# Feature blocks of a two-block transformer forward pass: a chunk worked off by output bank instead of by k-tile

## The chip, the cores and the metric

The kernel runs on one core of one Trainium2 chip. The metric is the device time of one execution in microseconds. Three runs of the kernel before gave 2224.47, 2224.82 and 2226.2 us; the median is 2224.82 us. The engines named here are PE (matmul; PEld is its weight load, which overlaps it), DVE, ACT, POOL and SP, which issues most DMAs.

## The reference

256 tokens of width 2048 pass through two blocks; everything is float32.

```python
# first block
hn = rms_norm(h, mix_norm);  proj = hn @ w_in                 # q, k, v, forget gates, recurrence inputs and gates
att_out = forgetting_attention(q, k, v, log_f)                # 8 heads
rnn_out = gelu(proj[COL_RG:]) * rg_lru(causal_depthwise_conv(proj[COL_RX:COL_RG]))
h = h + concat([att_out, rnn_out]) @ w_out
h = h + hierarchical_moe(rms_norm(h, ffn_norm))               # 32 experts, two per token
h = h + sigmoid(rms_norm(h, ple_norm) @ w_ple_gate) * (p @ w_ple_up)
# second block
qa..vc = split(rms_norm(x, g_mix) @ w_in_2)                   # three kinds of attention, 16 heads
x = x + concat([diff_attention, moba_attention, dilated_attention]) @ w_out_2
x = x + memory_cross_attention(rms_norm(x, g_cross), rms_norm(mem, g_mem))
g, u = split(rms_norm(x, g_ffn) @ w_up)                       # 2048 -> 2 * 5632
x = x + (silu(conv(g)) * u) @ w_down
return rms_norm(x, g_final)
```

What matters for the change are the products of activations with big weight matrices whose result is wanted with features on the partitions: the queries and keys and the recurrence inputs of `w_in`, part of `w_in_2`, the memory's keys and queries, and the whole of `w_up`.

## The kernel before

**Three products for one.** A float32 product is made of three products of a rounded type: each operand x is split into a high part and the rest (xh, xl; whi, wlo), and xh·whi + xl·whi + xh·wlo is summed. The weights come from HBM by SP in chunks of 128 x 1024 numbers into a ring of eight buffers (`raw`). ACT rounds a chunk to `whi` (L1460), DVE subtracts and writes `wlo` over the raw numbers (L1973), and PE waits for `lo_ready` (in `chunk`) before it uses a chunk. The last matmul on a chunk raises `chunk_used`, on which the next load into that buffer and the rounding wait.

**Feature blocks.** For a block of 256 output features, `features` takes one of the two accumulators `acc[b]`, each 1024 float32 columns on 128 partitions, two banks of 512. A bank holds 128 output features (`ct` is 0 or 1): its first 256 columns collect xh·whi for the 256 tokens, its last 256 columns collect xl·whi and xh·wlo. A chunk of `feature_chunk` holds four k-tiles (128 input features each) of 256 output features; four chunks make the 2048 inputs. For one k-tile and one bank there are two matmuls. The long one (L738) has a 128 x 128 piece of `whi` as its weights and streams two strips of 256 columns, xh and xl of that k-tile (`ahl[:, :, k, :]`), into all 512 columns. The short one (L741) has the same piece of `wlo` as its weights and streams xh alone into the last 256 columns. Each matmul has its own weight load. When a block is done, DVE adds the two halves of each bank (L2044), scales (L2046) and frees the accumulator with `acc_free`.

**Wide features.** `wide_features` makes two feature blocks at once from chunks of two k-tiles by 512 output features; `half(w, c, b)` is a chunk's work for one accumulator. It is called three times, for the first block of each projection behind a norm, where the norm's transposes stand between its chunks.

**Where they stand.** `features` and `feature_chunk` make the first projections, run in the gaps of both attentions (`rg_blocks`, `projections`), and make the up projection behind its wide start: one call, and then a loop of ten steps of two calls, until about 1975 us. PE's order is written out by hand. The products whose result is wanted with tokens on the partitions (`token_chunk`, `three`, L717) stream weights of 512 columns and are not touched; neither is the expert part (L1162, L1242).

Of the kernel before, what the change touches and what calls it, by code (L numbers as in the profile page):

```python
# [27 lines left out]
P = 128  # L28
S = 256
TT = S // P  # L30
D = 2048
KT = D // P
# [92 lines left out]
def program(nc, I, out):  # L125
    ctx = ExitStack()
    with ctx:
# [577 lines left out]
        def _(pe):  # L705
            n, bl = Count(), Count()
# [3 lines left out]
            def three(o, wh, wl, ah_, al_, first, last, weights_stationary):  # L710

                pairs = ((wh, ah_), (wh, al_), (wl, ah_))
                if not weights_stationary:
                    pairs = ((wh, ah_), (wl, ah_), (wh, al_))
                for j, (w, a) in enumerate(pairs):
                    lhsT, rhs = (w, a) if weights_stationary else (a, w)
                    mm = pe.matmul(o, lhsT, rhs, start=first and j == 0, stop=last and j == 2, skip_group_check=True)  # L717
                return mm

            def take():  # L720

                b = bl.n % 2
                if bl.i is not None or bl.n >= 2:
                    pe.wait_ge(acc_free[b], bl.at(0, 2))
                bl.n += 1
                return acc[b]

            def chunk(k=2):

                pe.wait_ge(lo_ready, n.at(1))  # L730
                s = n.n % RING
                n.n += 1
                return tuple(w[:, s, :].rearrange("p (k n) -> p k n", k=k) for w in (whi, wlo))

            def both_terms(out, wh, wl, ahl, k, first, last, tiles):

                for ct in range(tiles):
                    pe.matmul(out(ct).rearrange("p (m n) -> p m n", m=2), wh[:, ct * P:ct * P + P], ahl[:, :, k, :], start=first,  # L738
                              stop=False, skip_group_check=True)
                for ct in range(tiles):  # L740
                    mm = pe.matmul(out(ct)[:, S:2 * S], wl[:, ct * P:ct * P + P], ahl[:, 0, k, :], start=False, stop=last,  # L741
                                   skip_group_check=True)
                return mm

            def feature_chunk(o, ahl, c):

                wh, wl = chunk(4)
                for k in range(4):
                    mm = both_terms(lambda ct: o[:, ct * 2 * S:(ct + 1) * 2 * S], wh[:, k, :], wl[:, k, :], ahl, 4 * c + k,
                                    c == 0 and k == 0, c == KT // 4 - 1 and k == 3, 2)  # L750
                mm.then_inc(chunk_used, 1)

            def features(ahl, before=None):

                for b in range(2):
                    o = take()
                    for c in range(KT // 4):
                        if before:
                            before(KT // 4 * b + c)
                        feature_chunk(o, ahl, c)  # L760

            def wide_features(ahl, before, first=0):

                o = [take()]

                def half(w, c, b):

                    f = slice(b * 256, b * 256 + 256)
                    for k in range(2):
                        mm = both_terms(lambda ct: o[b][:, ct * 2 * S:(ct + 1) * 2 * S], w[0][:, k, f], w[1][:, k, f], ahl, 2 * c + k,  # L770
                                        c == 0 and k == 0, c == KT // 2 - 1 and k == 1, 2)
                    return mm

                ahead = []
                for c in range(first):
                    before(c)
                    ahead.append((c, chunk()))
                    half(ahead[-1][1], c, 0)
                o.append(take())
                for c, w in ahead:  # L780
                    half(w, c, 1).then_inc(chunk_used, 1)
                for c in range(first, KT // 2 - 2):
                    before(c)
                    w = chunk()
                    half(w, c, 0)
                    half(w, c, 1).then_inc(chunk_used, 1)
                last = []
                for c in range(KT // 2 - 2, KT // 2):
                    before(c)
                    last.append((c, chunk()))  # L790
                for c, w in last:
                    mm = half(w, c, 0)
                mm.then_inc(half_done, 1)
                for c, w in last:
                    half(w, c, 1).then_inc(chunk_used, 1)
# [163 lines left out]
            for t in range(RNN_T):  # L959
                if t >= 2:  # L960
# [3 lines left out]
                          skip_group_check=True).then_inc(gate_mm, 1)  # L964
# [8 lines left out]
            for k in range(KT):  # L973
                mm = three(tp[0][:, 0:S], f_hi[:, k * 8:k * 8 + P], f_lo[:, k * 8:k * 8 + P], xh[:, k, :], xl[:, k, :],
                           k == 0, k == KT - 1, True)
# [50 lines left out]
            def rg_blocks(s, half):  # L1026

                for _ in range(FILL1[s] - 1 if half else 1):
                    c = rg.n % 4
                    if c == 0:  # L1030
                        rg_out.append(take())
                    feature_chunk(rg_out[-1], xhl, c)
                    rg.n += 1
# [33 lines left out]
            for k in range(KT):  # L1067
                if k % 2 == 0:
                    before(k // 2)
                w = slice(k * N_ROUTER, k * N_ROUTER + P)  # L1070
                mm = three(ps[0][:, 0:S], rt_hi[:, w], rt_lo[:, w], xh[:, k, :], xl[:, k, :], k == 0, k == KT - 1, True)
            mm.then_inc(rt_mm, 1)
            pe.wait_ge(rt_copy, 1)
            for t in range(TT):
                mm = pe.transpose(ps[1][:, t * P:t * P + P], lgT[:, t * P:t * P + P], ident[:, :])
            mm.then_inc(rt_tp, 1)

            def embedding(k):
# [12 lines left out]
                      skip_group_check=True).then_inc(rank_mm, 1)  # L1091
# [232 lines left out]
            def projections(count):  # L1324

                for _ in range(count):
                    i = n.n - n2
                    if i >= END2[-1]:
                        mixed_chunk(i - END2[-1])
                        continue  # L1330
                    b = bl.n - at2 - 1
                    if b < 0 or i == END2[b]:
                        out_2[:] = [take()]
                        b += 1
                    c = i - (END2[b - 1] if b else 0)
                    if BLOCKS2[b][0] == QK:
                        feature_chunk(out_2[0], xhl, c)
                    else:
                        token_chunk(out_2[0], current, c)
                    if n.n - n2 == END2[-1]:  # L1340
                        out_2.clear()
# [1669 lines left out]
```

## Time and profile before

| | |
|---|---|
| median of three runs | 2224.82 us (2224.47 to 2226.2) |
| span of the profiled execution | 2226.0 us |
| PE busy | 2156.0 us, 97% |
| DVE, ACT busy | 1316.3 us (59%), 900.9 us (40%) |
| long matmuls of feature blocks, L738 on xhl | 2496, mean 398 ns, 790.6 us |
| short matmuls of feature blocks, L741 on xhl | 2496, mean 278 ns, 490.8 us |
| mean granted clock of PE | 0.997 |

The profiled execution's own time is known by its span alone; the runs are other executions. Matmuls are pipelined, so the time of one matmul in the table is longer than the distance between the starts of two, and the times of two neighbours overlap: what a matmul adds to the time is read from starts. Line numbers are those of the kernel before; in the changed kernel L738 is L739 and L741 is L742.

### The profile page before, as it was taken

How to read it: one execution, taken by the hardware profiler on the slowest of the kernel's cores; microseconds unless marked ns; L12 is line 12 of the kernel's file. 1: busy time of each engine (PE TensorE's matmuls, PEld its weight loads, DVE VectorE, ACT ScalarE, POOL GpSimd, SP SyncE). 2: the span in 40 equal slices, each digit the busy share in tenths (PEclk: the TensorE clock that was granted, in tenths of full speed). 3: DMA queues.
4: the chain of work that ended last, by engine and by line, in shares of the span. 5: the costliest groups of instructions: out<-in, count | busy, mean ns of one | idle time of the engine just before them, and what ended most of it. 6: DMA issues, size and time to landing. Idle time of an engine off the chain costs nothing.

```text
span 2226.0 us, 31963 instructions
## 1 busy us (share of the span) xinstructions
PE 2156.0 (97%) x12035; PEld 1698.3 (76%) x12035; DVE 1316.3 (59%) x1788; ACT 900.9 (40%) x1188; POOL 15.7 (1%) x30
## 2 busy tenths in 40 slices
PE   9999999999889888999999999999999999999998
PEld 8887888655445444888888888888888888888886
DVE  7798566432222223766667665777777777764453
ACT  4564455411111112554435454554434343433342
POOL 1000000000000000000000000000000000000000
PEclk9999999999999999999999999999999999999999
DMA  7765466899999998556654555546666665666664
GB/s 252 214 204 152 133 186 207 319 421 420 420 422 421 421 421 336 178 173 218 211 173 162 162 157 185 169 152 190 189 188 188 188 188 188 188 209 191 196 191 131
DMA packets 283328, 518.39 MB, mean 233 GB/s; under 512 B 22048, under 2 KB 194128, under 8 KB 258512
## 3 DMA queue, kind: packets, MB, share of 16 engines
q1 hardware_dynamic: 280416, 505.50, 66.2%
q0 software_dynamic: 2800, 11.34, 1.5%
q8 instruction: 77, 1.26, 0.2%
q14 instruction: 35, 0.29, 0.0%
HBM read 514.63 MB, written 5.27 MB: 234 GB/s over the span
## 4 chain that ended last, share of the span: by engine, by line
PE 81%; DMA 11%; DVE 5%; ACT 2%; issue 1%; SPq 0%; DVEq 0%; ACTq 0%
PE acc L717 29%; PE acc L738 25%; PE acc L741 12%; DMA mw<-in_w_expert_up 7%; PE ps L1162 5%; PE acc L1242 3%; DMA mw<-in_w_expert_gate 2%; DVE wlo L1973 2%; DMA mw_late<-in_w_expert_up 2%; PE tp L826 1%; PE ps L894 1%; PE tp L1120 1%; PE tp L1110 0%; PE tp L909 0%; PE ps L841 0%
## 5 line engine op out<-in xcount | busy, mean ns | idle before, releaser
L1973 DVE TENSOR_TENSOR wlo<-raw,whi 128x1024 fp32r<-128x1024 f32 x572 | 675.9, 1220 | 209.5 <-ACT whi L1460 205.3
L738 PE MATMUL acc<-xhl,whi 128*128 128x512 f32 x2496 | 790.6, 398 | 1.6 <-DVE wlo L1973 0.7
L1460 ACT ACTIVATE whi<-raw 128x1024 fp32r<-128x1024 f32 x572 | 582.0, 1054 | 350.1 <-DMA raw<-in_w_down 132.1
L741 PEld LDWEIGHTS acc<-xhl,wlo 128*128 128x128 f32 x2496 | 468.9, 188 | 110.8
L741 PE MATMUL acc<-xhl,wlo 128*128 128x256 f32 x2496 | 490.8, 278 | 0.0
L738 PEld LDWEIGHTS acc<-xhl,whi 128*128 128x128 f32 x2496 | 381.4, 189 | 5.8 <-issue 3.0
L1162 PE MATMUL ps<-mw,xg_turn 128*64 128x256 f32 x1536 | 177.2, 384 | 29.3 <-DMA mw<-in_w_expert_gate 22.6
L1162 PEld LDWEIGHTS ps<-mw,xg_turn 128*64 128x64 f32 x1536 | 111.3, 138 | 98.7 <-issue 27.9
L717 PE MATMUL acc<-whi,xhl 128*128 128x512 f32 x480 | 155.9, 395 | 0.0
L717 PE MATMUL acc<-whi,ah 128*128 128x512 f32 x336 | 130.7, 389 | 0.0
L717 PE MATMUL acc<-wlo,ah 128*128 128x512 f32 x336 | 130.7, 389 | 0.0
L717 PE MATMUL acc<-whi,al 128*128 128x512 f32 x336 | 130.7, 389 | 0.0
L2570 DVE TENSOR_TENSOR h<-tp,h 128x512 f32<-128x512 f32 x75 | 50.2, 686 | 100.5 <-PE tp L1121 100.5
L717 PEld LDWEIGHTS acc<-whi,xhl 128*128 128x128 f32 x480 | 90.1, 188 | 21.3 <-issue 2.9
L2591 DVE SCALAR_TENSOR_TENSOR yl<-acc,w_slot,yh 128x1024 fp32r<-128x1024 f32 x30 | 37.1, 1279 | 116.0 <-ACT yh L1734 116.0
L1800 ACT ACTIVATE sg<-ps 128x256 f32<-128x256 f32 x16 | 6.2, 385 | 234.4 <-PE ps L1162 229.3
L717 PE MATMUL acc<-wlo,xhl 128*128 128x512 f32 x240 | 93.5, 390 | 0.0
L1242 PE MATMUL acc<-mw,hid_t 128*64 128x512 f32 x400 | 89.4, 596 | 0.5 <-ACT hid_t L1741 0.5
L717 PE MATMUL acc<-whi,phl 128*128 128x512 f32 x256 | 81.7, 394 | 2.1 <-DVE phl L2063 2.1
L717 PE MATMUL acc<-whi,qkr 128*128 128x512 f32 x256 | 83.0, 396 | 0.0
L1537 ACT ACTIVATE e<-sneg,stat 128x256 f32<-128x256 f32 (+1 forms) x56 | 25.5, 456 | 141.8 <-DVE stat L2130 141.8
L1924 ACT ACTIVATE ah<-af 128x512 f32 (+1 forms) x21 | 13.3, 632 | 171.3 <-DVE af L2874 171.3
(457 smaller groups left out, 2394.9 us busy)
## 6 DMA issues: line engine op xcount, KB each, us to landing
raw<-in_w_in SPq DMA_DIRECT2D x352, 256.0 KB, 3.0
raw<-in_w_up SPq DMA_DIRECT2D x352, 256.0 KB, 2.9
mw<-in_w_expert_up SPq DMA_DIRECT2D x52, 1024.0 KB, 16.5
mw<-in_w_expert_gate SPq DMA_DIRECT2D x50, 1024.0 KB, 17.4
mw<-in_w_expert_down SPq DMA_DIRECT2D x48, 1024.0 KB, 17.7
raw<-in_w_down SPq DMA_DIRECT2D x176, 256.0 KB, 3.3
raw<-in_w_out SPq DMA_DIRECT2D x128, 256.0 KB, 3.1
raw<-in_w_ple_gate SPq DMA_DIRECT2D x64, 256.0 KB, 3.3
```

The source lines that it names most:

```text
L717: mm = pe.matmul(o, lhsT, rhs, start=first and j == 0, stop=last and j == 2, skip_group_check=True)
L738: pe.matmul(out(ct).rearrange("p (m n) -> p m n", m=2), wh[:, ct * P:ct * P + P], ahl[:, :, k, :], start=first, stop=False, skip_group_che ...
L741: mm = pe.matmul(out(ct)[:, S:2 * S], wl[:, ct * P:ct * P + P], ahl[:, 0, k, :], start=False, stop=last, skip_group_check=True)
L826: mm = pe.transpose(tp[g % 2][:, j * S + t * P:j * S + t * P + P], src[:, t, f], ident[:, :])
L894: mm = pe.matmul(o[:, c0:c1], q[:, t * P:t * P + P], k[:, 0:w], start=True, stop=scores_extra is None, skip_group_check=True)
L1162: mm = pe.matmul((up_out(g) if c // 2 else ps[0][:, 0:256])[r, :], x_e, w[:, 2 * e + k // 4, k % 4 * 256:(k % 4 + 1) * 256], start=c % 2 = ...
L1242: mm = pe.matmul(acc[c][r, n5], hid_t[:, j, r], w[:, 2 * e + c, n5], start=j == 0, stop=j == 1, skip_group_check=True)
L1460: act.activation(whi[:, m % RING, :], raw[:, m % RING, :], ACT.Copy).then_inc(hi_ready, 1)
L1537: o = act.activation(dst[:, c0:c1], sneg[:, m % 2, c0:c1], ACT.Exp, bias=stat[:, m % 2, t:t + 1], scale=-1.0, accum_out=stat[:, m % 2, 2 + ...
L1973: dve.tensor_tensor(wlo[:, m % RING, :], raw[:, m % RING, :], whi[:, m % RING, :], ALU.subtract).then_inc(lo_ready, 1)
L2570: dve.tensor_tensor(hh, slots_tp[b][:, :], hh, ALU.add).then_inc(t_read[b], 1)
L2591: dve.scalar_tensor_tensor(yl[:, cs], acc[b][:, :], w_slot[:, g:g + 1], yh[:, cs], ALU.mult, ALU.subtract).then_inc(y_ready, 1)
```

## The change

`both_terms` made the matmuls of one k-tile for both banks: long, long, short, short. It now makes those of all k-tiles of a chunk, one bank at a time: all longs of the first bank, all its shorts, then the same for the second bank. `feature_chunk` hands it four k-tiles, `half` two.

```diff
-            def both_terms(out, wh, wl, ahl, k, first, last, tiles):
+            def both_terms(out, wh, wl, ahl, k0, ks, first, last, tiles):
 
                 for ct in range(tiles):
-                    pe.matmul(out(ct).rearrange("p (m n) -> p m n", m=2), wh[:, ct * P:ct * P + P], ahl[:, :, k, :], start=first,
-                              stop=False, skip_group_check=True)
-                for ct in range(tiles):
-                    mm = pe.matmul(out(ct)[:, S:2 * S], wl[:, ct * P:ct * P + P], ahl[:, 0, k, :], start=False, stop=last,
-                                   skip_group_check=True)
+                    for k in range(ks):
+                        pe.matmul(out(ct).rearrange("p (m n) -> p m n", m=2), wh[:, k, ct * P:ct * P + P], ahl[:, :, k0 + k, :],
+                                  start=first and k == 0, stop=False, skip_group_check=True)
+                    for k in range(ks):
+                        mm = pe.matmul(out(ct)[:, S:2 * S], wl[:, k, ct * P:ct * P + P], ahl[:, 0, k0 + k, :], start=False,
+                                       stop=last and k == ks - 1, skip_group_check=True)
                 return mm
...
                 wh, wl = chunk(4)
-                for k in range(4):
-                    mm = both_terms(lambda ct: o[:, ct * 2 * S:(ct + 1) * 2 * S], wh[:, k, :], wl[:, k, :], ahl, 4 * c + k,
-                                    c == 0 and k == 0, c == KT // 4 - 1 and k == 3, 2)
+                mm = both_terms(lambda ct: o[:, ct * 2 * S:(ct + 1) * 2 * S], wh, wl, ahl, 4 * c, 4, c == 0, c == KT // 4 - 1, 2)
                 mm.then_inc(chunk_used, 1)
...
                     f = slice(b * 256, b * 256 + 256)
-                    for k in range(2):
-                        mm = both_terms(lambda ct: o[b][:, ct * 2 * S:(ct + 1) * 2 * S], w[0][:, k, f], w[1][:, k, f], ahl, 2 * c + k,
-                                        c == 0 and k == 0, c == KT // 2 - 1 and k == 1, 2)
-                    return mm
+                    return both_terms(lambda ct: o[b][:, ct * 2 * S:(ct + 1) * 2 * S], w[0][:, :, f], w[1][:, :, f], ahl, 2 * c, 2,
+                                      c == 0, c == KT // 2 - 1, 2)
```

PE's instructions in the kernel before, where the first attention's first gap is filled with a chunk (`negsel` belongs to the scores ahead of it):

```order
L1022 MATMUL ps<-c_cum,negsel 128x256
L738 MATMUL acc<-xhl,whi 128x512 x2
L741 MATMUL acc<-xhl,wlo 128x256 x2
L738 MATMUL acc<-xhl,whi 128x512 x2
L741 MATMUL acc<-xhl,wlo 128x256 x2
```

The same place in the changed kernel, the whole chunk and the next scores:

```order
L1019 MATMUL ps<-c_cum,negsel 128x256
L739 MATMUL acc<-xhl,whi 128x512 x4
L742 MATMUL acc<-xhl,wlo 128x256 x4
L739 MATMUL acc<-xhl,whi 128x512 x4
L742 MATMUL acc<-xhl,wlo 128x256 x4
L891 MATMUL ps<-qk_63 128x128
```

Groups of two longs and two shorts, the two banks in turn, have become four longs and four shorts into one bank and four and four into the other.

PE's instructions in the kernel before at the end of the up projection's loop and the start of the down projection (`ah` and `al` are the parts of its input):

```order
L738 MATMUL acc<-xhl,whi 128x512 x2
L741 MATMUL acc<-xhl,wlo 128x256 x2
L1425 REGISTER_ALU
L1425 COMPARE_AND_BRANCH
L717 MATMUL acc<-whi,ah 128x512
L717 MATMUL acc<-wlo,ah 128x512
L717 MATMUL acc<-whi,al 128x512
```

The same place in the changed kernel:

```order
L739 MATMUL acc<-xhl,whi 128x512 x4
L742 MATMUL acc<-xhl,wlo 128x256 x4
L1422 REGISTER_ALU
L1422 COMPARE_AND_BRANCH
L717 MATMUL acc<-whi,ah 128x512
L717 MATMUL acc<-wlo,ah 128x512
L717 MATMUL acc<-whi,al 128x512
```

Four shorts instead of two now stand ahead of the down projection's longs, which have not moved. In `wide_features` the rows read alike in both kernels, two longs and two shorts: there the second long has become that of the next k-tile in the same bank.

## Rows read from the trace of the kernel before

**Rows 1.** The page: shares of the span, and the clock in 40 slices.

```profile
PE 2156.0 (97%) x12035; PEld 1698.3 (76%) x12035; DVE 1316.3 (59%) x1788; ACT 900.9 (40%) x1188; POOL 15.7 (1%) x30
...
PEclk9999999999999999999999999999999999999999
```

**Rows 2.** Busy time by engine in the up projection's stretch (stretch, its length, engines).

```profile
1530.00:1975.00 445.00, 445.00 (x2557) 388.30 (x2556) 337.80 (x400) 183.55 (x200) 0.00 (x0) 1.00 0.61 188
```

**Rows 3.** The page's groups: busy us, mean ns of one, idle before.

```profile
L738 PE MATMUL acc<-xhl,whi 128*128 128x512 f32 x2496 | 790.6, 398 | 1.6 <-DVE wlo L1973 0.7
...
L741 PE MATMUL acc<-xhl,wlo 128*128 128x256 f32 x2496 | 490.8, 278 | 0.0
...
L717 PE MATMUL acc<-whi,ah 128*128 128x512 f32 x336 | 130.7, 389 | 0.0
...
L717 PE MATMUL acc<-whi,al 128*128 128x512 f32 x336 | 130.7, 389 | 0.0
```

**Rows 4.** Groups of the stretch 1530 to 1970 us.

```profile
L738 PE MATMUL acc<-xhl,whi 128*128 128x512 f32 x1265 | 397.4, 395 | 0.0
L741 PE MATMUL acc<-xhl,wlo 128*128 128x256 f32 x1264 | 248.3, 278 | 0.0
...
L1973 DVE TENSOR_TENSOR wlo<-raw,whi 128x1024 fp32r<-128x1024 f32 x157 | 181.7, 1219 | 2.7 <-ACT whi L1460 0.5
L1460 ACT ACTIVATE whi<-raw 128x1024 fp32r<-128x1024 f32 x160 | 160.5, 1051 | 90.2 <-DMA raw<-in_w_up 85.5 <-DMA raw<-in_w_down 4.7
```

**Rows 5.** Timeline of PE, the up projection (start us, us, what).

```profile
1530.34 0.63 PE L738 MATMUL acc<-xhl,whi 128*128 128x512 f32 x2
...
1970.63 0.63 PE L738 MATMUL acc<-xhl,whi 128*128 128x512 f32 x2
```

**Rows 6.** Timeline of PE, from the up to the down projection.

```profile
1975.28 0.39 PE L741 MATMUL acc<-xhl,wlo 128*128 128x256 f32 x2
1975.51 0.40 PE L717 MATMUL acc<-whi,ah 128*128 128x512 f32 x1
...
1975.97 0.39 PE L717 MATMUL acc<-whi,al 128*128 128x512 f32 x1
1976.20 0.39 PE L717 MATMUL acc<-whi,ah 128*128 128x512 f32 x1
...
1978.69 0.39 PE L717 MATMUL acc<-whi,al 128*128 128x512 f32 x1
```

**Rows 7.** Groups of the stretch 161.4 to 167.2 us.

```profile
L717 PE MATMUL tp<-xhl,f_hi 128*128 128x256 f32 x32 | 5.7, 281 | 0.0
```

**Rows 8.** Timeline of PE, forget gates and the longs behind them.

```profile
161.23 0.40 PE L741 MATMUL acc<-xhl,wlo 128*128 128x256 f32 x2
161.46 0.40 PE L717 MATMUL tp<-xhl,f_hi 128*128 128x256 f32 x2
...
167.03 0.29 PE L717 MATMUL tp<-xhl,f_lo 128*128 128x256 f32 x1
167.15 0.39 PE L717 MATMUL acc<-whi,xhl 128*128 128x512 f32 x1
167.39 0.40 PE L717 MATMUL acc<-wlo,xhl 128*128 128x512 f32 x1
...
169.69 0.39 PE L717 MATMUL acc<-whi,xhl 128*128 128x512 f32 x1
```

**Rows 9.** Timeline of PE, the first groups behind a stream of longs.

```profile
981.16 0.61 PE L738 MATMUL acc<-xhl,whi 128*128 128x512 f32 x2
...
981.85 0.63 PE L738 MATMUL acc<-xhl,whi 128*128 128x512 f32 x2
...
982.55 0.40 PE L738 MATMUL acc<-xhl,whi 128*128 128x512 f32 x1
```

**Rows 10.** Timeline of PE's weight loads in the up projection.

```profile
1530.22 0.31 PEld L738 LDWEIGHTS acc<-xhl,whi 128*128 128x128 f32 x2
1530.57 0.42 PEld L741 LDWEIGHTS acc<-xhl,wlo 128*128 128x128 f32 x2
1530.92 0.30 PEld L738 LDWEIGHTS acc<-xhl,whi 128*128 128x128 f32 x2
```

## The prediction

> **What bounds the kernel now.** I read the engines' shares first, then the table of stretches, then the grouped instructions, then single starts in the timeline. PE is busy 97% of the span of 2226.0 us, and its granted clock stands at the top digit, the level of 2.4 GHz, in every slice [rows 1]: there is no clock to win back. In the stretch from 1530 to 1975 us, the up projection of the second feed-forward part, PE is busy for all 445.00 of 445.00 us [rows 2]. There it does almost only the two lines that the change rewrites. The "long" matmul (L738, 512 columns) and the "short" one (L741, 256 columns) stand in the whole trace with 2496 each on xhl [rows 3]; the call on hhl adds 64 each (2 blocks, 4 chunks, 4 k-tiles, 2 feature tiles). ACT and DVE prepare a chunk's weights in 1.05 and 1.22 us [rows 4], while PE works about 2.8 us on a chunk (below). So what the change saves or costs per matmul goes to the end unhidden, and nothing that PE could newly wait for is near.
>
> **What it moves.** 2560 longs and 2560 shorts stay as they are: same operands, same weight loads, the same wait at a chunk's head and the same signal on its last matmul. Only their order inside a chunk changes. Before, long and short come in groups of two longs and two shorts, 1280 groups. After, a chunk of `feature_chunk` is four longs and four shorts into one output bank, then the same for the other. `wide_features` (3 calls, 16 k-tiles, 2 halves: 96 groups) has only two k-tiles at a time, so it keeps runs of two longs and two shorts and only the bank and the weights of each change place; I cost it at nothing, bounded by what a run of one bank could cost below. The other 1184 groups become 592 sets of eight.
>
> **A group today.** From 1530.34 to 1970.63 us are 440.29 us [rows 5]; the 1264 longs in that window [rows 4] are 632 groups: 0.6967 us each, 2.79 us for a chunk of four. A matmul of 512 columns in a stream of nothing but such matmuls, each with its own weights, starts 2.72 / 12 = 0.2267 us after the one before (from 1975.97 to 1978.69) [rows 6]. That stream (whi,ah, then wlo,ah, then whi,al) stays in one bank for three matmuls and then goes to the other; the one before a stay and the one before a change have the same mean, 389 ns [rows 3]. So neither staying in a bank nor leaving it costs a long anything that the trace shows. Take two longs off a group and 0.6967 - 2 x 0.2267 = 0.2433 us are left for two shorts, 0.1217 each.
>
> **Runs of shorts.** The new order has runs of four shorts adding into the same half of a bank. The trace has such runs: 48 matmuls of 256 columns into one place of tp, behind two shorts of L741 (32 with f_hi, 16 with f_lo) [rows 7, 8]. From 161.23 to 169.69 us are 8.46 us, with 50 shorts and 11 longs in them. The longs at 0.2267 are 2.49, so 5.97 / 50 = 0.1193 us for a short. The distance between starts inside the run is less, (167.03 - 161.46) / 47 = 0.1185, and the first long behind it, from 167.15 to 167.39, takes 0.24. A run of shorts thus leaves a rest that the next longs pay. A run of two followed by longs alone says the same [rows 6]: from 1975.28 to 1978.69 are 3.41 us with two shorts and 14 longs, 3.41 - 3.17 = 0.24, so 0.12 for a short. In a run of two and in one of fifty a short costs the same 0.119, and what counts is the number of shorts, not the order.
>
> **What is left over.** A group is 0.6967, and 2 x 0.2267 + 2 x 0.1193 = 0.6920: 4.7 ns a group fit neither number. Either they come with the change of length, long to short and back. Then a set of eight, which has one such round where it had two, saves 4.7 ns: 592 x 4.7 = 2.8 us. Or they belong to the long itself, whose moving operand here is two strips of 256 (the high and the low part) and not 512 in a row. Then nothing changes. For the first speaks the one place where groups begin behind a stream of longs [rows 9]: the first group takes 0.69 (981.16 to 981.85), the second 0.70 (to 982.55). For the second speaks that the missing part could show only later, as the rest of a run does. I take half, -1.4 us.
>
> **The sum.** Longs 0, shorts 0, rounds -1.4, `wide_features` 0: -1.4 us on the profiled execution, 2226.0 to 2224.6 us. That span is 1.2 us above the median of the runs, 2224.82, and inside their 2224.47 to 2226.2, so little lies around it; on the median it is 2223.4 us, -0.06%. From both sides: if the longs of the new order ran at 0.2267 and the shorts at the 0.1185 that separates starts, with no rest, a set would take 1.381 us instead of 1.393, -7.5 us. If the longs kept the 0.233 that they take now and the shorts rose to 0.1185 as in the long run, +6.2 (second rival).
>
> The Trainium skill ("TensorE: Matmul & The Clock Gate", section "Back-to-back issue gap") gives the distance of isolated matmuls as columns over 2.4 GHz and 2.5 ns: as an estimate from that page 215.8 and 109.2 ns, whatever the order, so that the sum would be zero. The trace disagrees on the size (227 and 119), and its leftover is why the order is open at all.
>
> **Rivals.** *Faster: the alternation itself is dear.* The long-short-long turns cost more than the leftover, and longer runs take it back in full: -7.5 us as bounded above, 2217.3. For it: a long behind shorts starts its successor 0.233 later, not 0.227 (the group means, 395 ns for L738 against 389 for the down projection's longs, differ by the same 6 [rows 3, 4]). Against it: fifty shorts in a row left a rest of 5.97 - 50 x 0.1185 = 0.04 us, so a longer run does not shed it.
>
> *Slower: shorts into one bank hold each other up.* Now two shorts in a row go to different banks, and L741's mean is 278 ns; the 48 into one place have 281 [rows 4, 7]. If that 3 to 4 ns is the price of adding where the one before has just added, three of four distances pay it, and the longs, if 0.233 is their own length with two strips, gain nothing. A set is then 4 x 0.233 + 3 x 0.1185 + 0.116 = 1.404 against 1.393, +10.5 ns, x 592 = +6.2 us, 2231.0. It decides from 7.5 ns a set on (4.4 us in all). Against it: longs into one bank show no such price [rows 6], and with the rest counted a short costs 0.119 in both kinds of run. The same place would be slower if a long could cover more than one weight load, since a run of four shorts would then meet uncovered loads. The skill's page (section "Step-by-step: what each phase is for") says that the queue pulls weight loads ahead of matmuls in flight. In the trace two loads of longs and two of shorts begin in each 0.70 us, as many as there are matmuls, and none runs further ahead [rows 10], so one load is covered at a time in either order.
>
> *No change at all* is within the forecast.
>
> **Chances.** A difference under 0.2%, 4.4 us, is about what a measurement of this kernel can't tell from no change. The forecast, -4.4 to +3 us around -1.4, has 0.60; the faster rival 0.23; the slower 0.17. So faster by over 0.2%: 0.23, within 0.2%: 0.60, slower: 0.17. The range reaches towards both rivals until about one in ten is left out on each side: 2218.0 to 2228.5 us.
>
> **What would show it.** Right: L738 and L741 keep 2560 each; a set of eight takes 1.388 to 1.394 us in the up projection; in a run the first long behind shorts takes 0.23, the third and fourth 0.227; shorts come 0.113 to 0.12 apart; PE idles nowhere anew. Wrong: a set under 1.386 or over 1.401 us; the mean of L741 well above 281 ns (one bank holds shorts up); or the mean of L738 at 389 with L741 still at 278 (the alternation was dear).

## The result and the profile after

The changed kernel took 2230.71 us, median of 11 runs (2228.02 to 2233.49), beside 2226.2 us for the kernel before in the same session (2224.47 to 2227.72): a ratio of 1.0019, 95% interval 1.0011 to 1.0027. It is slower by 4.5 us; the forecast was 1.4 us faster, with a range that ended at 2228.5. The profiled executions differ by 3.5 us in span.

The page of the changed kernel, first PE's share and the clock, then the two lines of the change with their counts, busy time and mean:

```profile
PE 2161.2 (97%) x12035; PEld 1704.2 (76%) x12035; DVE 1316.0 (59%) x1788; ACT 900.5 (40%) x1188; POOL 15.7 (1%) x30
...
PEclk9999999999999999999999999999999999999999
...
L739 PE MATMUL acc<-xhl,whi 128*128 128x512 f32 x2496 | 695.7, 397 | 1.6 <-DVE wlo L1970 0.7
...
L742 PE MATMUL acc<-xhl,wlo 128*128 128x256 f32 x2496 | 404.2, 281 | 0.0
```

Counts, share, clock and the idle time of 1.6 us are those of before [rows 1, 3]. The mean of the shorts went from 278 to 281 ns and that of the longs from 398 to 397: neither tells the loss, since ends are modelled and neighbours overlap. The stretch 1530 to 1975 us of the changed kernel, PE's busy time first:

```profile
1530.00:1975.00 445.00, 445.00 (x2539) 388.84 (x2537) 335.70 (x399) 183.54 (x200) 0.00 (x0) 1.00 0.61 187
```

PE is still busy for every nanosecond of it, at the same granted clock, but does 2539 matmuls where it did 2557 [rows 2]: the profile shows no new wait, and the same matmuls stand further apart. (Records of neighbours overlap by some 0.16 us, so a shorter wait would not show as idle time. It would have to be at a chunk's head, where the semaphores are; but the first set of a chunk, up to the start of the second, holds no such wait and is the longer of the two, 1.406 us against 1.401.) How far apart is read from starts. The changed kernel's timeline of PE in the up projection (start us, us, what):

```profile
1529.91 1.09 PE L739 MATMUL acc<-xhl,whi 128*128 128x512 f32 x4
1530.84 0.64 PE L742 MATMUL acc<-xhl,wlo 128*128 128x256 f32 x4
...
1969.15 1.09 PE L739 MATMUL acc<-xhl,whi 128*128 128x512 f32 x4
```

From 1529.91 to 1969.15 are 439.24 us and 313 sets of eight: 1.4033 us a set, where two groups of before take 2 x 0.6967 = 1.3934 [rows 5]. That is 9.9 ns a set; if all 592 sets lost as much, 5.9 us.

Where it reached the clock: the timeline from the memory's keys to the down projection, of the kernel before and then of the changed one.

```profile
1403.12 0.63 PE L738 MATMUL acc<-hhl,whi 128*128 128x512 f32 x2
```

```profile
1403.13 1.09 PE L739 MATMUL acc<-hhl,whi 128*128 128x512 f32 x4
...
1978.50 0.63 PE L742 MATMUL acc<-xhl,wlo 128*128 128x256 f32 x4
1978.97 0.40 PE L717 MATMUL acc<-whi,ah 128*128 128x512 f32 x1
...
1981.06 0.39 PE L717 MATMUL acc<-whi,ah 128*128 128x512 f32 x1
...
1982.42 0.39 PE L717 MATMUL acc<-whi,ah 128*128 128x512 f32 x1
```

Before, from 1403.12 to the first long of the down projection at 1975.51 [rows 6] are 572.39 us; after, 575.84, so 3.45 us more. 352 of the 592 sets lie in there (16 on hhl and 336 of the up projection), 9.8 ns each. Starts at the same kind of landmarks give 0.84 us more from the first of these matmuls to the forget gates, 0.13 in the first attention and 0.59 in the second block's projections: 1.56 us for the other 240 sets, which stand in shorter stretches, 6.5 ns each. So the sets lost 5.0 us in all. Ahead of the first of them 0.19 us were lost, and the expert part, which holds none of them and has PE idle for 38.0 us before and 36.6 after between 430 and 870 us, mostly for DMA, was 1.67 us shorter in this one execution. Together that is the 3.5 us between the spans.

The last rows show a second thing. Behind four shorts the down projection's longs start 0.232 us apart for nine longs (1978.97 to 1981.06), then 0.2267 for six (to 1982.42). From 1978.50 to 1982.42 are 3.92 us with four shorts and 15 longs: 3.92 - 15 x 0.2267 = 0.52, or 0.13 for a short. Behind two shorts the same count gave 0.12.

### The profile page after: what moved, and what is told of

It reads as the page before. It is cut to its first block, busy times and chain, and to the rows that moved or that the text cites. A ratio compares the mean times of both kernels' runs of the same rounds, so it can differ in the third digit from the quotient of the medians.

```text
span 2229.5 us, 31963 instructions
## 1 busy us (share of the span) xinstructions
PE 2161.2 (97%) x12035; PEld 1704.2 (76%) x12035; DVE 1316.0 (59%) x1788; ACT 900.5 (40%) x1188; POOL 15.7 (1%) x30
## 4 chain that ended last, share of the span: by engine, by line
PE 78%; DMA 11%; DVE 7%; ACT 2%; issue 1%; SPq 0%; DVEq 0%; ACTq 0%
PE acc L717 29%; PE acc L739 23%; PE acc L742 12%; DMA mw<-in_w_expert_up 7%; PE ps L1159 5%; PE acc L1239 3%; DVE wlo L1970 3%; DMA mw<-in_w_expert_gate 2%; DMA mw_late<-in_w_expert_up 2%; PE tp L823 1%; PE ps L891 1%; PE tp L1117 1%; PE ps L838 0%; PE tp L1107 0%; DVE qk L2041 0%
## 5 line engine op out<-in xcount | busy, mean ns | idle before, releaser
L739 PE MATMUL acc<-xhl,whi 128*128 128x512 f32 x2496 | 695.7, 397 | 1.6 <-DVE wlo L1970 0.7
L739 PEld LDWEIGHTS acc<-xhl,whi 128*128 128x128 f32 x2496 | 424.1, 189 | 58.3 <-issue 3.0
L742 PEld LDWEIGHTS acc<-xhl,wlo 128*128 128x128 f32 x2496 | 389.3, 189 | 57.7
L742 PE MATMUL acc<-xhl,wlo 128*128 128x256 f32 x2496 | 404.2, 281 | 0.0
```

The costliest lines, as they stand in the source:

```text
L742: mm = pe.matmul(out(ct)[:, S:2 * S], wl[:, k, ct * P:ct * P + P], ahl[:, 0, k0 + k, :], start=False, stop=last and k == ks - 1, skip_grou ...
```

## Experiments

All start from the changed kernel and edit only `both_terms`, unless said. "A set" is four longs and four shorts. A reference for it, called the floor here, comes out of the second run below: longs that have settled start 226.7 ns apart and shorts 120.0, so 4 x 226.7 + 4 x 120 = 1387 ns. That nothing goes below it is not shown (the run of fifty shorts was at 118.5 [rows 8]). Times with an interval are medians of 10 or 11 runs; those without are one run.

### Runs of one, and of eight

```diff
# e1_run1
+                for k in range(ks):
+                    for ct in range(tiles):
+                        long(ct, k)
+                        mm = short(ct, k)
# e2_run8
+                for k in range(ks):
+                    for ct in range(tiles):
+                        long(ct, k)
+                for k in range(ks):
+                    for ct in range(tiles):
+                        mm = short(ct, k)
```

> Runs of one: long, short, long, short, one k-tile and one bank after the other, all else as in the kernel before. Theory A (a longer run of shorts costs more per short; runs of two cost 1.393 us for a set of four longs and four shorts, runs of four 1.403): a set takes 1.393 us or less, 1.388 if the step from four to two goes on, and the time is 0 to 3 us below the kernel before. Rival T (the prediction's leftover: each turn from long to short and back costs 4.7 ns): a set has four turns where it had two, 1.393 + 0.009 = 1.402 us, and the time is about 5 us above the kernel before. Rival B (the change is slow because four shorts add into one bank): runs of one stay in one bank for two matmuls only, set 1.393, time as before.

> Runs of eight, the banks in turn: a chunk of four k-tiles makes its eight longs, bank 0 and bank 1 alternating, then its eight shorts the same way (the wide blocks have runs of four). Theory A: runs cost by their length and not by their bank, so a set takes 1.403 us or more, and the time is 5 to 12 us above the kernel before. Rival T: a set has half a turn, 1.386 us, some 4 us below. Rival B: no two neighbours add into one bank, so a set takes 1.393 us and the time is that of the kernel before.

Runs of one (e1): 2225.62 us, ratio to the kernel before 0.9991 (0.9982 to 1.0). Runs of eight (e2): 2227.93, ratio 1.0003 (0.9994 to 1.0013). The timeline of PE with runs of one, early in the first projection and in the up projection:

```profile
139.92 0.40 PE L738 MATMUL acc<-xhl,whi 128*128 128x512 f32 x1
140.15 0.28 PE L742 MATMUL acc<-xhl,wlo 128*128 128x256 f32 x1
...
145.93 0.40 PE L738 MATMUL acc<-xhl,whi 128*128 128x512 f32 x1
...
1530.08 0.39 PE L738 MATMUL acc<-xhl,whi 128*128 128x512 f32 x1
...
1969.99 0.40 PE L738 MATMUL acc<-xhl,whi 128*128 128x512 f32 x1
```

From 139.92 to 145.93 are 17 pairs: 0.3535 us each, a set of 1.414 (1.413 over whole cycles, since this rhythm repeats every three pairs of 350, 361 and 349 ns). From 1530.08 to 1969.99 are 1269 pairs: 0.3467, a set of 1.387, which is the floor; here pairs of 350 and 343 ns take turns. The instructions and their order are the same in both places. By the distances of their pairs some 180 of the 640 sets stand in stretches of the slower rhythm, and a stretch that has settled in one of the two keeps it to its end. Rival T's 5 us above the kernel before did not come, and no expectation had two rhythms.

The timeline with runs of eight, its wide blocks (which have runs of four there, the banks in turn) and the up projection:

```profile
1486.23 1.08 PE L738 MATMUL acc<-xhl,whi 128*128 128x512 f32 x4
...
1497.44 1.09 PE L738 MATMUL acc<-xhl,whi 128*128 128x512 f32 x4
...
1530.03 2.00 PE L738 MATMUL acc<-xhl,whi 128*128 128x512 f32 x8
1531.87 1.12 PE L742 MATMUL acc<-xhl,wlo 128*128 128x256 f32 x8
...
1965.79 2.00 PE L738 MATMUL acc<-xhl,whi 128*128 128x512 f32 x8
```

In the up projection 156 rounds of sixteen take 435.76 us: 2.793, a set of 1.397. Inside a round the mean distances are 233, 236, 228, 232, 231 ns for the first longs, then 226.7 to the end, and 113, 119, then 120.0 for the shorts: the first five longs behind shorts come late, by up to 9 ns, and then they have settled. 1.397 is none of the three numbers that were expected; rival B's 1.393 is the nearest, and what speaks against it is the wide blocks. In the wide blocks, from 1486.23 to 1497.44, eight sets with runs of four take 1.401 each, as in the changed kernel, though neighbours go to different banks.

The other half of that comparison is in the changed kernel itself. Its wide blocks have runs of two in one bank:

```profile
1488.20 0.63 PE L739 MATMUL acc<-xhl,whi 128*128 128x512 f32 x2
...
1493.77 0.62 PE L739 MATMUL acc<-xhl,whi 128*128 128x512 f32 x2
```

Eight groups in 5.57 us, 0.696 each: what a group with the banks in turn takes [rows 5]. So one bank or two makes next to no difference (1.403 and 1.401 us a set); runs of four against runs of two do. Neighbours in one bank also stream different k-tiles, where with the banks in turn they share one; that makes no difference either, unless the two cancel.

### The long's two strips

The high and the low part of a k-tile were laid side by side, so that a long streams 512 columns in a row; first in the order of before (e3), then in the changed order (e4).

```diff
-        xhl = at("xhl", 64, [P, 2, KT, S], F32R)
+        xhl = at("xhl", 64, [P, KT, 2, S], F32R)[:, :, :, :].rearrange("p k m s -> p m k s")
-        hhl = at("hhl", 0, [P, 2, KT, S], F32R)
+        hhl = at("hhl", 0, [P, KT, 2, S], F32R)[:, :, :, :].rearrange("p k m s -> p m k s")
```

> The kernel before with the high and low parts of the activations laid out side by side for each k-tile, so that a long streams 512 columns in one strip and not two strips of 256 from places 16 KB apart; order as before. Theory S (the excess belongs to the two-strip long: one-strip longs take 226.7 ns and pay shorts' rest without loss): a group of two longs and two shorts takes 2 x 226.7 + 2 x 119.3 = 692 ns instead of 696.7, and the time falls by 1280 x 4.7 = 6 us. Theory A without S (only the runs count): 696.7 ns and no change.

> The changed kernel with the same side-by-side layout: runs of four longs and four shorts into one bank, longs of one strip. Theory S: a set takes 4 x 226.7 + 4 x 119.3 = 1.384 us, the same as two groups of the layout alone, 6 us below the kernel before. Theory A without S: 1.403 us as in the changed kernel, 4 to 6 us above the kernel before.

The timeline of PE in e3, then in e4:

```profile
1530.30 0.63 PE L738 MATMUL acc<-xhl,whi 128*128 128x512 f32 x2
...
1970.59 0.62 PE L738 MATMUL acc<-xhl,whi 128*128 128x512 f32 x2
```

```profile
1530.35 1.09 PE L739 MATMUL acc<-xhl,whi 128*128 128x512 f32 x4
...
1969.60 1.09 PE L739 MATMUL acc<-xhl,whi 128*128 128x512 f32 x4
```

The order of before: 2226.56 us, ratio 0.9995 (0.9986 to 1.0004), 632 groups of 696.7 ns. The changed order: 2229.34, ratio 1.0011 (1.0002 to 1.002), 313 sets of 1403 ns. Both are what they are with two strips. The leftover of the prediction does not belong to the long itself.

### The loads

Runs of eight, with shorts that stream 128 columns (e5: half of xh·wlo is left out), and with 64 columns of weights in the shorts (e6: half of the features' xh·wlo is left out).

```diff
# e5_half
+                        mm = short(ct, k, w=P)
# e6_narrow
+                        mm = short(ct, k, f=64)
```

> As the run-of-eight kernel (eight longs, then eight shorts, banks in turn), but each short streams 128 columns instead of 256 (the product xh·wlo is left out for the second half of the tokens). Theory W (in a run of shorts the pace of 0.120 us is set by the weight load of 128 columns, not by the 256 columns streamed): shorts stay 0.108 to 0.120 us apart, and a round of 16 takes at least 2.68 us (2.79 before). Rival M (the pace is the streaming, 256 columns at 2.4 GHz = 0.107, plus a fixed 0.013 per matmul): shorts fall to 0.053 + 0.013 = 0.067 us, a round to 2.37 us.

> As the run-of-eight kernel, but the weights of a short are 64 columns instead of 128 (xh·wlo is left out for the second 64 features of each bank); it still streams 256 columns. Theory W: the load is half as long, shorts come 0.107 to 0.113 us apart, and the longs behind them start 0.227 apart at once: a round of 16 takes 8 x 0.227 + 8 x 0.113 = 2.72 us or less. Rival M: shorts stay at 0.120 us, the round at 2.79 us.

The timeline of the shorts' loads (PEld) in e5:

```profile
1529.90 0.86 PEld L742 LDWEIGHTS acc<-xhl,wlo 128*128 128x128 f32 x7
1530.68 1.70 PEld L738 LDWEIGHTS acc<-xhl,whi 128*128 128x128 f32 x8
```

The timeline of PE in e6:

```profile
1529.65 2.00 PE L738 MATMUL acc<-xhl,whi 128*128 128x512 f32 x8
1531.49 1.08 PE L742 MATMUL acc<-xhl,wlo 128*64 128x256 f32 x8
...
1964.68 2.00 PE L738 MATMUL acc<-xhl,whi 128*128 128x512 f32 x8
```

In e5 a round takes 2.747 us. The first short takes 59 ns to the next, and the others start 112 ns apart on the mean, as their loads do (0.78 us for seven), although they stream half as much: from there on the load is what paces them. (The first long behind them takes 283 ns; with the 59 that is a short and a long.) A short of 256 columns at 113 to 120 ns stands just above that. In e6 a round is 435.03 us / 158 = 2.753 where it was 2.793; nearly all of it came from the shorts, which went from 120.0 to 113.3 ns apart. The longs behind them kept their lateness (232, 236, 228, 232, 231 ns, then 226.7). So theory W has the shorts right and the longs wrong: a short's load sets a part of a short, but its width isn't what makes the longs late. The Trainium skill ("TensorE: Matmul & The Clock Gate", section "LDWEIGHTS (loading the stationary operand)") has a load's time grow with its columns, an estimate from that page of 106.7 ns for 128. The trace agrees that it grows, but its loads are longer: in e6 those of 128 columns stand in it with 188 ns on the mean and those of 64 with 134. e5's distance of 112 is near the estimate, and half the columns took 6.7 ns off a short, not half a load.

The same with 64 columns of weights in the longs and full shorts (all but a block's first k-tile, which opens the bank):

```diff
# e12_narrow_long
+                        f = P if first and k == 0 else 64
+                        pe.matmul(out(ct)[0:f, :]..., wh[:, k, ct * P:ct * P + f], ahl[:, :, k0 + k, :], ...)
```

> The run-of-eight kernel with 64-column weights for the longs (128 only for the first k-tile of a block; the long's product is left out for the second 64 features of each bank in the other 15 k-tiles). It asks whether a long's own weight load is what makes the first longs behind shorts late. If so (theory K), longs behind a run of shorts come 0.227 us apart or less at once, and a round loses 0.020 us or more against 2.793. If not, the first five keep their 0.233, 0.236, 0.228, 0.233, 0.231 and a round stays within 0.01 of 2.793.

```profile
1531.76 2.01 PE L748 MATMUL acc<-xhl,whi 128*64 128x512 f32 x8
...
1969.26 1.09 PE L748 MATMUL acc<-xhl,whi 128*64 128x512 f32 x4
```

157 rounds take 437.50 us: 2.787 each. The longs, whose loads are half as wide, still come late and no longer settle (234, 231, 232, 227, 227, 234, 230, 236 ns), which neither of the two expectations has. So the width of the longs' own loads is not what makes them late either.

### Fewer shorts, and shorts set otherwise

Eight longs and four shorts, or two, all of one bank (the other shorts are left out):

```diff
# e7_8l4s
+                for k in range(ks):
+                    mm = short(0, k)
# e8_8l2s
+                for k in (0, ks - 1):
+                    mm = short(0, k)
```

> Eight longs, then four shorts of bank 0 only (xh·wlo is left out for the second 128 features of a block; four longs and two shorts in the wide blocks). It asks what a run of four leaves when enough longs follow to pay it. Theory P (the rest that a run of shorts leaves is paid by up to five longs; a run of four with only four longs behind it never gets clear, and that is what the change costs): a round takes 8 x 0.2267 + 4 x 0.120 = 2.293 us plus at most 0.005. Rival L (a run of four costs 0.017 us in any company): 2.310 us.

> Eight longs, then two shorts of bank 0 (the other six shorts of a chunk are left out). Theory P and rival L agree: 8 x 0.2267 + 2 x 0.120 + 0.003 = 2.057 us for a round; 0.238 for the two shorts, as behind the up projection's last group, would give 2.052.

The timeline of PE in e7:

```profile
1840.14 2.02 PE L738 MATMUL acc<-xhl,whi 128*128 128x512 f32 x8
1842.00 0.63 PE L742 MATMUL acc<-xhl,wlo 128*128 128x256 f32 x4
1842.47 2.02 PE L738 MATMUL acc<-xhl,whi 128*128 128x512 f32 x8
```

A round is 2.33 (2.327 for most, 2.314 for those of the first part), against 8 x 226.7 + 4 x 120 = 2.293 at the floor: 20 to 34 ns are lost, more than theory P (at most 5) and rival L (17) had. In the rounds of 2.314 the last two longs have settled (226 and 227 ns); in those of 2.327 they have not by the eighth (235, 233, 236, 224, 231, 236, 228, 233 ns). So here too one and the same order has two speeds. In e8 it is 2.073 for most of the rounds without a wait, against 2.053: 20 ns, and again more than expected. In e7's wide blocks, four longs and two shorts, it is 1.1635 against 1.1467: 17 ns. So in these runs a round of four or eight longs loses some 17 to 34 ns, with two, four or eight shorts in it, where two longs and two shorts lose 3 (0.6967 against 0.6933) and one and one nothing, in the better rhythm. That looked like a rule on the number of longs, and the next two were made to break it: two longs, one short, two longs, three shorts (e9); and four, one, four, seven (e10). All work is done in both.

```diff
# e9_l2_s1s3
+                    for ct, j in waiting[:1] if k % 2 == 0 else waiting:
+                        mm = short(ct, j)
# e10_l4_s1s7
+                    if ks == 4 and k == 1:
+                        short(*waiting.pop(0))
+                for ct, j in waiting:
+                    mm = short(ct, j)
```

> Longs always two in a row, shorts in runs of one and three in turn (long long short, long long short short short); the wide blocks too. Theory N (what a turn from shorts to longs costs hangs on how many longs follow in a row, since the first five behind a short come late: 0.003 us for two longs, 0.017 for four, 0.020 for eight; the length of the run of shorts does not count): two turns with two longs each, a set of eight takes 1.393 us as in the kernel before. Rival R (the length of the run of shorts counts): between runs of two and of four, about 1.398 us.

> Longs always four in a row, shorts in runs of one and seven in turn (a chunk: four longs, one short, four longs, seven shorts; the wide blocks have four and four). Theory N: two turns with four longs each, 16 matmuls take 8 x 0.2267 + 8 x 0.120 + 2 x 0.0167 = 2.807 us, as two sets of the changed kernel. Rival R: a run of one costs nothing and one of seven 0.020, so 2.793 us.

The timeline of PE in e9:

```profile
1529.80 0.63 PE L738 MATMUL acc<-xhl,whi 128*128 128x512 f32 x2
1530.27 0.28 PE L742 MATMUL acc<-xhl,wlo 128*128 128x256 f32 x1
1530.39 0.63 PE L738 MATMUL acc<-xhl,whi 128*128 128x512 f32 x2
1530.85 0.52 PE L742 MATMUL acc<-xhl,wlo 128*128 128x256 f32 x3
...
1969.35 0.63 PE L738 MATMUL acc<-xhl,whi 128*128 128x512 f32 x2
```

And in e10:

```profile
1529.92 1.08 PE L738 MATMUL acc<-xhl,whi 128*128 128x512 f32 x4
1530.84 0.98 PE L742 MATMUL acc<-xhl,wlo 128*128 128x256 f32 x7
...
1967.43 1.08 PE L738 MATMUL acc<-xhl,whi 128*128 128x512 f32 x4
```

In e9 311 sets take 439.55 us: 1.413 each, the dearest of the full orders in time, with runs of only two longs; 2234.38 us beside 2226.1 for the kernel before (median of 15). Both numbers that were expected are too low. In e10 157 rounds take 437.51 us: 2.787, a set of 1.393, as cheap as before with runs of four longs; 2227.04 us. Neither the length of the runs nor their number alone sets the price: with two turns from longs to shorts a set loses 7 ns (before) or 27 (e9), with one 17 (the change) or 7 (e10).

### What came before

A chunk of two longs and two shorts and then six times one and one:

```diff
# e11_reset
+                    if k == 0:
+                        for ct in range(tiles):
+                            long(ct, k)
+                        for ct in range(tiles):
+                            mm = short(ct, k)
+                        continue
+                    for ct in range(tiles):
+                        long(ct, k)
+                        mm = short(ct, k)
```

> Each chunk (and each half of a wide chunk) begins with long long short short for its first k-tile and goes on with long, short, long, short. The kernel with runs of one ran at 1.387 us a set where it fell into one rhythm, and at 1.413 where it fell into another, which it then kept. If a group of two puts the rhythm right at each chunk, a chunk takes 0.697 + 3 x 0.693 = 2.777 us everywhere, against 2.787 before: 296 x 0.010 = 3 us below the kernel before. If it doesn't, some stretches run at 2.83 a chunk and the time is as before or above.

2228.8 us, ratio 1.0012 (1.0003 to 1.0021). The heads of five chunks in the timeline of PE, each a pair of longs:

```profile
1552.00 0.63 PE L738 MATMUL acc<-xhl,whi 128*128 128x512 f32 x2
...
1554.82 0.63 PE L738 MATMUL acc<-xhl,whi 128*128 128x512 f32 x2
...
1557.59 0.62 PE L738 MATMUL acc<-xhl,whi 128*128 128x512 f32 x2
...
1560.41 0.63 PE L738 MATMUL acc<-xhl,whi 128*128 128x512 f32 x2
...
1563.19 0.63 PE L738 MATMUL acc<-xhl,whi 128*128 128x512 f32 x2
```

The chunks take 2.82, 2.77, 2.82 and 2.78 us in turn, and go on so through the up projection, all with the same instructions in the same order. So the price depends on the state in which the chunk before left PE, and the pair at the head doesn't bring the better rhythm: behind it the pairs of one chunk run in the better rhythm and those of the next in the slower.

### Narrow weights in both orders

Longs and shorts with 64 columns of weights (but for a block's first longs), in the order of before (e13) and in the changed order (e14). Half of the features are left out.

```diff
+                    w = P if first and k == 0 else 64
...
+                        mm = short(ct, k, f=64)
```

> The kernel before's order (two longs, two shorts, banks in turn) with 64-column weights for every long and short but the first k-tile's longs (the product is left out for the second 64 features of each bank). Theory H (the order matters because a short lasts about as long as a 128-column weight load, and the two wait for each other): with loads of half the length longs take 0.227 and shorts 0.113 in any order, a group 0.680 us, and this kernel and the next take the same per set, 1.360 us. Rival Q (the longs behind shorts come late whatever is loaded): a group takes 0.685 us or more, and the two orders differ by more than 0.005 us a set.

> The changed kernel's order (four longs, four shorts, one bank) with the same 64-column weights. Theory H: 1.360 us a set, as the other. Rival Q: another time than twice the group of the other; with what the run-of-eight kernel with narrow shorts lost at a turn, 0.033 us, up to 1.393 us.

The timeline of PE in e13, then in e14:

```profile
1530.05 0.62 PE L748 MATMUL acc<-xhl,whi 128*64 128x512 f32 x2
1530.51 0.39 PE L742 MATMUL acc<-xhl,wlo 128*64 128x256 f32 x2
...
1969.12 0.63 PE L748 MATMUL acc<-xhl,whi 128*64 128x512 f32 x2
```

```profile
1529.75 1.08 PE L748 MATMUL acc<-xhl,whi 128*64 128x512 f32 x4
1530.66 0.62 PE L742 MATMUL acc<-xhl,wlo 128*64 128x256 f32 x4
...
1963.90 1.08 PE L748 MATMUL acc<-xhl,whi 128*64 128x512 f32 x4
```

The order of before: 628 groups in 439.07 us, 0.6992 each, a set of 1.398; with smaller loads it is slower than with full ones, 1.393 (2229.11 us beside 2224.97, one run each). The changed order: 315 sets in 434.15 us, 1.378 each (2217.59 us). The two orders have changed places, and theory H, by which both would take 1.360, is refuted. The ranking that this change met is that of these loads with these runs, not a property of the runs alone.

## Why the prediction was wrong

A set is four longs and four shorts in each row; the loss is what the set takes over the floor of 1387 ns.

| order (full loads) | set, ns | loss, ns |
|---|---|---|
| one and one, better rhythm | 1387 | 0 |
| two and two, banks in turn (before) | 1393 | 7 |
| 4, 1, 4, 7 (e10) | 1393 | 7 |
| eight and eight (e2) | 1397 | 10 |
| four and four (the change; banks in turn as well, e2's wide blocks) | 1403 (1401) | 17 (15) |
| 2, 1, 2, 3 (e9) | 1413 | 27 |
| one and one, other rhythm | 1413 | 27 |

- *The step that failed* is "In a run of two and in one of fifty a short costs the same 0.119, and what counts is the number of shorts, not the order." The runs showed in its place that the order counts: with the same eight matmuls a set took 1387 to 1413 ns. Counted as the prediction counted, (1403 - 4 x 226.7) / 4, a short in a run of four costs 124 ns, where it cost 121.7 in a run of two. The step laid a line between two lengths, and the cost of a mixed stream lies on no line: it went 120, 121.7, 124, 122.5 for runs of one (in the better rhythm; 126.7 in the other), two, four and eight. Of the two witnesses, the run of fifty held other weights and is met once in the program, and the run of two was a single one followed by longs alone, read to 10 ns. Neither was a steady alternation, which is what the up projection does for some 470 us.
- *The rule that the order costs nothing*, an estimate of the prediction from the Trainium skill, fell as well. The Trainium skill ("TensorE: Matmul & The Clock Gate", section "Back-to-back issue gap") gives its numbers for the distance by the columns alone. These runs disagree on more than the size, since the order moved a set. The same section of the Trainium skill says that in a stream of loads and matmuls both set the spacing. That fits e5, e6 and e13 better, but gives no number for an order.
- *The leftover* was real: 7 ns a set over the floor (4.7 a group by the prediction's sizes). That it belongs to the long's two strips is refuted by e3 and e4. That it belongs to each change of length, so that half as many changes cost half as much, is refuted too: it grew from 7 to 17 ns. Half of it was booked as a gain, -1.4 us; the change lost 9.9 ns a set in the up projection, 5.0 us in all its stretches, and 4.5 between the medians.
- *The slower rival* named the size (+10.5 ns a set, +6.2 us) and a set of 1.404, by luck, since it had the wrong mechanism. It priced shorts that add into one bank. Runs of two in one bank take what they take with the banks in turn, and runs of four with the banks in turn cost what they cost in one bank. The rise of the shorts' mean from 278 to 281 ns, which it rested on, is there in the profile after, and comes with the run's length: e2's shorts have 281 ns in its wide blocks and 282 in the up projection, with the banks in turn.
- *The faster rival* had part of the truth: an order near the floor exists. It isn't longer runs but runs of one, and only in one of their two rhythms.
- *What held:* PE bound throughout, the clock, the counts, no new idle time, `wide_features` at no cost (0.696 a group after, 0.697 before), and the signs set out to tell right from wrong: "a set ... over 1.401 us" is what the profile showed. So did the third and fourth long: they were to settle at 0.227, and are at 232 and 228 ns on the mean.
- *What stays open* is why a set costs what it does. Shown: it isn't the bank, the moving operand's strips, PE waiting for data, the width of the shorts' loads or of the longs' alone, the length of the runs alone or their number alone; and it depends on the state in which PE comes to the set (e1, e7, e11). Not shown: what that state is. That loads and matmuls fall in and out of step with each other would fit e5, e13 and e14, though not in the form of theory H, and no run tells it from another memory in PE or in what feeds it.

The best version is the one with runs of one: 0.9991 of the kernel before (0.9982 to 1.0), which is hardly more than no change, and below the changed kernel's 1.0019 (1.0011 to 1.0027).

## What to carry to other kernels

Where one engine is busy all the time and an edit only changes its order, take the cost of the new order from a steady stretch of that very order, with the same shapes and loads; the cost of a matmul in one mix doesn't add up to its cost in another, and a row from elsewhere bounds it only to some 2% (1387 to 1413 ns here, both ends of it from one and the same order). Give a mechanism that is argued and a size that is argued separate chances: here the size came true without the mechanism.

## What the runs showed of the hardware

- The same instructions in the same order ran at two steady speeds, 1.387 and 1.413 us a set, within one execution, and kept the one they were in (e1); with two longs ahead they went from the one to the other at each chunk (e11, 2.78 and 2.82 us). Eight longs and four shorts had two speeds as well (e7, 2.314 and 2.327 us a round).
- Behind shorts the next longs came late, by up to 9 ns each, before they settled at 226.7: five behind a run of eight (e2), nine of the down projection's behind a run of four, and in e7's slower rounds they had not settled by the eighth.
- Matmuls of 128 columns with 128 columns of weights start 112 ns apart, as their loads do (e5); of 256 columns with the same loads 120.0 in a settled run (e2), and with 64 columns of weights 113.3 (e6).
- Halving all weights made one order slower (1.393 to 1.398 us a set, e13) and the other faster (1.403 to 1.378, e14).
